# Normalised rows transposed by DMA instead of on the tensor engine

**Profiler page.** The page is one execution under the profiler, slowest core; times in us unless marked ns, Lnnn a source line. Parts: engine busy times, 40 slices in busy tenths (PEclk is TensorE's granted clock), DMA queues, the critical chain, the costliest instruction groups (busy, mean ns, idle before and its releaser), DMA issues.

```text
span 4460.0 us, 63958 instructions; the slowest of 8 cores (4431.2 to 4460.0 us)
## 1 busy us (share of the span) xinstructions
PE 4180.2 (94%) x21504; PEld 1885.0 (42%) x21504; DVE 2083.3 (47%) x3038; ACT 1876.4 (42%) x3585; POOL 997.4 (22%) x1061
## 2 busy tenths in 40 slices
PE   4799699899999999999999999999999999999988
PEld 2344244344444444444444444444444444444444
DVE  2555255463553545345454544545454454545432
ACT  3645254353434526244352624335263443526322
POOL 0000000000323232232322223232222323223133
PEclk8899899999999999999999999999999999999999
DMA  8376996587335353533535353353535335353422
GB/s 171 58 141 126 210 181 139 187 192 214 133 130 187 112 187 140 177 131 123 189 121 187 133 184 132 122 187 121 187 133 178 129 128 183 127 186 129 164 95 92
DMA packets 107092, 673.68 MB, mean 151 GB/s; under 512 B 13074, under 2 KB 13651, under 8 KB 37140
## 3 DMA queue, kind: packets, MB, share of 16 engines
q1 hardware_dynamic: 73492, 516.81, 33.1%
q0 software_dynamic: 27920, 140.00, 15.7%
q10 hardware_dynamic: 5360, 12.78, 0.9%
HBM read 688.87 MB, written 69.99 MB: 170 GB/s over the span
## 4 chain that ended last, share of the span: by engine, by line
PE 76%; DVE 8%; DMA 5%; issue 5%; ACT 3%; POOL 2%; DVEq 0%; ACTq 0%; SPq 0%; POOLq 0%
PE ps L308 74%; DMA yp<-tmpf 4%; DVE tmpf L336 3%; DVE hst L336 2%; ACT junk L315 1%; POOL stt L325 1%; PE ps L460 1%; DVE xt L325 1%; ACT L313 1%; POOL big L325 1%; DMA gS<-g 1%; DMA gvf<-b_s 0%; DMA gvf<-w_s 0%; DVE stt L332 0%; POOL tmpf L325 0%
## 5 line engine op out<-in xcount | busy, mean ns | idle before, releaser
L308 PE MATMUL ps<-big,ring 128*128 128x512 bf16 x12032 | 2706.2, 382 | 69.7 <-DVE tmpf L336 63.5
L308 PEld LDWEIGHTS ps<-big,ring 128*128 128x128 bf16 x12032 | 1148.6, 98 | 1490.5 <-issue 198.5
L308 PE MATMUL ps<-ring,big 128*128 128x512 bf16 (+1 forms) x5376 | 1143.8, 371 | 24.5 <-DVE kTs L322 11.7
L313 ACT ACTIVATE big<-ps 128x512 bf16<-128x512 f32 (+1 forms) x640 | 430.6, 681 | 844.3 <-PE ps L308 457.8
L325 POOL TENSOR_TENSOR big<-tmpf 128x512 bf16<-128x512 f32 x390 | 516.6, 1325 | 1203.5 <-ACT tmpf L320 928.0
L308 PEld LDWEIGHTS ps<-ring,big 128*128 128x128 bf16 x5376 | 523.9, 98 | 595.6 <-issue 42.8
L313 ACT ACTIVATE y<-ps 64x512 bf16<-64x512 f32 (+2 forms) x1024 | 488.5, 478 | 54.7 <-ACT y L313 1.5
L336 DVE SCALAR_TENSOR_TENSOR tmpf<-tmpf,ps 128x512 f32<-128x512 f32 x352 | 241.0, 685 | 540.2 <-ACT tmpf L313 540.2
L315 ACT ACTIVATE junk<-ps 128x512 bf16<-128x512 f32 x260 | 155.1, 597 | 698.1 <-PE ps L308 690.6
L609 DVE RECIPROCAL dent<-dent 128x256 f32<-128x256 f32 (+1 forms) x264 | 442.3, 1693 | 7.4
L325 POOL TENSOR_TENSOR stt<-stt,negh 128x1 f32<-128x1 f32 (+1 forms) x255 | 195.3, 768 | 1107.2 <-DVE stt L329 768.3
(11 more groups left out here) (103 smaller groups left out, 1972.6 us busy)
## 6 DMA issues: line engine op xcount, KB each, us to landing
ring<-s_win SPq DMA_DIRECT2D x149, 1024.0 KB, 5.6
ring<-s_wfi SPq DMA_DIRECT2D x147, 1024.0 KB, 5.0
ring<-s_wfo SPq DMA_DIRECT2D x52, 1024.0 KB, 5.0
ring<-wfi POOLq DMA_DIRECT2D x29, 1024.0 KB, 13.4
ring<-s_wap SPq DMA_DIRECT2D x28, 1024.0 KB, 11.0
ring<-s_wgp SPq DMA_DIRECT2D x28, 1024.0 KB, 10.8
ring<-s_wout SPq DMA_DIRECT2D x28, 1024.0 KB, 5.2
ring<-w_in POOLq DMA_DIRECT2D x27, 1024.0 KB, 12.5
```

Source lines behind the costliest of these rows:

```text
L308: m.op(PE, lambda e: e.matmul(out, lhsT=lhsT, rhs=rhs, start=start, stop=stop), reads=reads, writes=[("ps", b)])
L313: m.op(ACT, lambda e: e.activation(out=out, in_=in_, func=func, scale=scale), reads=reads, writes=writes)
```

**Timings so far.**

- time, median of 3 runs: 4480.3 us (4455.73 to 5036.79)
- profiled execution: 4461.69 us
- its span, slowest core: 4460.0 us (cores 4431.2 to 4460.0)
- mean granted TensorE clock: 0.982 to 0.985 of full speed
- TensorE busy: 4180.2 us (94%)
- VectorE busy: 2083.3 us (47%)
- ACT busy: 1876.4 us (42%)
- GpSimd busy: 997.4 us (22%)
- chain that ended last: TensorE 76%, VectorE 8%, DMA 5%, issue 5%, ACT 3%

**Reference program.**

```python
h = rms_norm(x, n_pre_mix)
q, k, v, zg, ga, gb = split(h @ w_in)
a = attention(q, k, v)                    # sliding window, sinks
u, gv = split(gelu(zg)); gv = layer_norm(gv, ln_g, ln_b)
bm = spatial_gate(u, gv, w_s, b_s)        # chunks of 128 positions
merged = sigmoid(ga) * (a @ w_attn_proj) + sigmoid(gb) * (bm @ w_gmlp_proj)
x = x + rms_norm(merged @ w_out, n_post_mix)
h2 = rms_norm(x, n_pre_ffn)
g, up = split(h2 @ w_ffn_in)
x = x + rms_norm((silu(g) * up) @ w_ffn_out, n_post_ffn)
```

**Modification.**

`norm_T` issues one transposing DMA from ACT's queue, SBUF to SBUF, for each block. It replaces the eight transposes on TensorE and the eviction on ACT. The helper `dma` gets a flag for it. The wait on the scaled rows moves to the DMA's issue on ACT, readers of `big` wait for the DMA's semaphore, and a buffer of `hst` is free once the DMA has completed.

```diff
-    def dma(self, eng, sem, out, in_, reads=(), writes=()):
+    def dma(self, eng, sem, out, in_, reads=(), writes=(), transpose=False):
         def emit(e):
+            if transpose:
+                return e.dma_start_transpose(out=out, in_=in_)
             return e.dma_start(out=out, in_=in_)
         return self._add(eng, emit, list(reads), list(writes), dma_sem=sem)
...
         def norm_T(t, b, c0):
             P = t["P"]
-            for kc in range(8):
-                m.op(PE, (lambda kc: lambda e: e.transpose(out=pTv[:, kc * P:(kc + 1) * P],
-                                                           in_=hst[0:P, b % 2, kc * 128:(kc + 1) * 128],
-                                                           identity=ident[0:P, 0:P]))(kc),
-                     reads=[("hst", b % 2), "ident"], writes=[("ps", pT_b)])
-            act(t["big"][:, c0:c0 + 8, b * P:(b + 1) * P], pTv[:, 0:8 * P].rearrange("p (k t) -> p k t", k=8), AF.Copy,
-                [("ps", pT_b)], BK(t, c0, c0 + 8, (b,)))
+            m.dma(ACT, ("tr", t["bk"], c0, b), t["big"][:, c0:c0 + 8, b * P:(b + 1) * P], hst[0:P, b % 2, :],
+                  reads=[("hst", b % 2)], writes=BK(t, c0, c0 + 8, (b,)), transpose=True)
```

**Outcome.** The edit cost 0.58% of the run time.

| | before | after |
|---|---|---|
| time, ratio to before | 1 | 1.0058, 95% interval 1.003 to 1.0086 |
| profiled execution | 4461.69 us | 4475.0 us |
| spans of the eight cores | 4431.2 to 4460.0 us | 4419.1 to 4473.5 us |
| granted clock of the cores | 0.982 to 0.985 | 0.969 to 0.974 |
| TensorE / ACT busy, slowest core | 4180.2 / 1876.4 us | 4086.9 / 1751.2 us |

The change makes the kernel 0.6% slower. The medians of all 26 runs (4537.86 us after, 4476.66 us before) contain executions in which the clock of one die was low; the ratio leaves those out.

What follows compares the result with a forecast made beforehand. TensorE, busy 94% of the span, was taken as the bound; 57 us of transposes and 55 us of idle time gave 4480 - 112 = 4368. With under 1 us lost per tile, the forecast was 4375 us, range 4320 to 4535.

Steps and rivals of the forecast that it cites:

- the idle time before them: TensorE idled 98.8 us before the transposes, 54.0 us on the scaled row block; perhaps 55 us of it goes.
- the forecast gain: On TensorE: 57 us for 130 transpose groups plus perhaps 55 us of idle time, about 112 us if nothing comes back.
- L: Time one transposing DMA takes; up to 9 us nothing is lost, beyond it each microsecond costs two per tile.
- the slack of 12.6 us: Before the feed-forward matmuls: a tile's last block is scaled at 2210.3, its readers start at 2222.9.
- The two buffers of scaled rows: The third block's scaling waits for the first DMA, the fourth's for the second; the fourth lands at 2204.7 + 2L.
- The other side as it was told: Each 256 KB transpose takes 14 us, each tile waits 10 us: 160 us in sixteen tiles, less 112, 4530 us; slower 0.25.

**Why the prediction was wrong.**

**What came true.** TensorE was named as the bound, and taking 1040 transposes and the idle time before them off its queue was put at 112 us, 7.0 us per tile. The forecast was 4375 us, 2% below before; the kernel became 0.6% slower. But with each core's span cut where the tiles' attention begins, the third to the fifteenth tile became 96.6 us shorter, 7.4 us per tile (means of eight cores). With the transposes of the start and the first two tiles put back on TensorE the kernel took 0.984 of the time before (0.977 to 0.991): there the forecast gain is in the result.

**What failed.** The step that failed is the latency: one value L near 9 us, from a DMA's issue to its landing, was taken for all 130 DMAs, with a loss of under 1 us per tile. At its fastest a block lands in 2.7 us, and beside bf16 weight loads the median was 5.4 us in one tile of the middle. But in the first two tiles the f32 weights are being loaded: while these tiles' blocks were transposed the DMA engines were 92% and 86% busy, against 59% in the middle. The trace of before could have told: in the same stages, with the transposes still on TensorE, the engines were 84%, 88% and 36% busy. The DMAs of the first tile took 17.3 us in the median and up to 46.0 us. The start, the first and the second tile became 17, 42 and 22 us longer: 81 us, the main cause of the outcome. Putting just those 21 blocks back took these three parts to within 2 us of before. Keeping the f32 loads up for three more uses of each weight block turned the third tile's gain of 9.6 us over TensorE transposes into a loss of 30.2 us.

The Trainium skill (DMA: Bandwidth & Descriptors, Rules for kernel authors) says that spreading DMAs over several issuing engines doesn't help bandwidth, since all share the same 16 DMA engines and interleave. The traces are in line with it: a transpose on ACT's queue landed after 46.0 us while GpSimd's queue loaded f32 weights, and after 2.7 us where the engines had room.

**What was left out.** First, the sum counted the lost ACT evictions and treated an issue as free. An issue held ACT for 1.25 us at best, more than the 1.02 us of the eviction that it replaced, and for up to 28.1 us in the early tiles; the q evictions behind it in ACT's order came late, and TensorE waited 6 to 9.5 us at a time for them. Second, TensorE's clock: where such gaps came, from 100 to 360 us, the granted clock went from 0.93 to 0.84. After a wait of 6.12 us eight matmuls ran at 1.2 GHz and took 3.57 us, where eight of the same shape took 1.89 us elsewhere in the trace, at 2.4 GHz; so part of the 81 us is the clock. Third, the slack of 12.6 us, from the scaling of a tile's last block to the matmuls that read it, holds only where the next tile's q, k and v matmuls stand between transposes and feed-forward. At the start and behind the last tile nothing stands there; TensorE waited 21.9 us at one point near the end, and the last part became 15.8 us longer. With those transposes on TensorE too it went from 404.5 to 392.6 us, against 392.2 before.

**The two buffers of scaled rows** were a mechanism of the forecast, and they did bind: VectorE waited 198.4 us in total for them, 40.9 us of it in one stretch of 51 us near the end of the first tile's output projection. There the chain ran as forecast, with a larger L: the third block's scaling waited 22.8 us for the first block's DMA, the fourth's 18.1 us for the second's (total, times and longest, in us):
```profile
DVE hst L338 <- DMA big<-hst: 40.9, 2, 22.8
```
How the early loss divides between VectorE's waits, ACT held at the issue, and blocks that land late was not separated; more buffers were not tried.

**The mean core against the slowest.** The means of the eight spans are equal (4445.2 and 4445.6 us): the gain of 96.6 us pays for 81.2 + 15.8. The time is that of the slowest core, and the spans spread more (54 us instead of 29). In the fifth to the fifteenth tile of the eight cores, 88 parts, none was more than 2.5 us above its tile's median before; after, four were 17 to 27 us above. One of them, in TensorE's timeline of the slowest core; the wait is behind late transposes, with landings of up to 22.4 us:
```profile
2018.49 1.91 PE L310 MATMUL ps<-ring,big 128*128 128x256 bf16 x16 [1.47 <-ACT big L315]
2029.32 1.01 PE L310 MATMUL ps<-ring,big 128*128 128x512 bf16 x2 [8.92 <-ACT big L315]
```
What makes the transposes of a single tile slow, stays open.

**The other side as it was told** (14 us for every DMA, so 10 us lost in each of sixteen tiles) was right in kind and wrong in place: the loss sits in three parts and the end, not in every tile.

**What to carry to other kernels.**

A median over a whole run must not price a DMA that will sit on the critical path: read the share of the DMA engines in each stage where it is to run, which the trace of before already has (0.84 and 0.88 against 0.36 here), and expect its landing to take many times as long where they are full. Work moved from the bounding engine to DMAs pays in stages with idle DMA engines and covered latency, so it may be right to move it there and to leave it where it was in the phases that load weights, at the start and at the end; that mix took 0.982 of the time before here (0.975 to 0.990). An issue on an engine that also evicts PSUM is not free: what stands behind it in that engine's order waits with it.

**What the hardware showed.**

- Issuing one transposing DMA of 128x1024 bf16 occupied ACT's sequencer for 1.25 us at least; the whole view of the kernel after has 28.1 us as the longest (ns, min/median/max). Issues of plain DMAs took 0.32 us on SyncE in the same trace.
```profile
L140 ACTq DMA_TRANSPOSE big<-hst x128: 1247/1264/28111, 21.6 to 4302.3; - x128
```
- The 130 blocks added 135,744 packets to ACT's queue (141,104 after, 5,360 before) and 33.7 MB, 248 bytes per packet.
- A 128x1024 block landed in 2.7 us at its fastest. The Trainium skill (VectorE: DVE Perf Modes, The three transpose paths) gives 1309 ns for a 128x128 bf16 transpose by DMA, by which eight in a row would be 10.5 us, an estimate; the measured block of eight landed in a quarter of that at its fastest, and in up to 46.0 us where the engines were full.
